# Where a square root is guarded against zero: from a maximum on the vector engine to the bias of the square root on ScalarE, in the recurrent gate of a hybrid decoder step

## The chip, the core and the metric

The kernel runs on one core of a Trainium2 chip. The core has engines that run their own instruction streams side by side and meet at semaphores: TensorE (PE in the rows; PEld is its weight load), VectorE (DVE), ScalarE (ACT), GpSimd (POOL) and SyncE (SP), which issues DMA transfers; ACT and POOL issue transfers too. The metric is the device time of one execution in microseconds; lower is better.

## The reference

One step of a decoder with one trunk layer over 592 tokens: 16 learned tokens and 512 prompt tokens of one sequence, and 8 new tokens of each of 8 running sequences, with 1024 channels. The layer has a gated linear recurrence and a gated linear attention side by side, merges them, and ends in a product-key expert layer. What matters here is the recurrence:

```
r = sigmoid(x @ wa + ba);  i = sigmoid(x @ wx + bx)        # x: the convolved input
log_a = -8 * r * softplus(-lam)
a = exp(log_a)
u = sqrt(-expm1(2 * log_a)) * (i * x)
h[t] = a[t] * h[t-1] + u[t]
ya = gelu(ga) * h
```

The kernel computes -expm1(2 log_a) as (1 + a*a) * tanh(-log_a), which is the same number: (1 + a*a) * (1 - a*a) / (1 + a*a). It can be zero where r is tiny, so the argument of the square root is guarded from below with 2 to the power -100.

## The kernel before

Channels lie on the 128 partitions, in 8 tiles, and tokens along the free dimension. The big products run on TensorE with each operand split into a high and a low part (fp32r), and three products per weight tile: high by high, high by low and low by high. A weight tile is loaded by SP into one of four buffers, then POOL rounds it (w_hi, L436) and subtracts (w_lo, L439). POOL may begin with tile n when tile n-2 has been multiplied (`tile_done`), so POOL moves at TensorE's pace.

The trunk's stages follow each other on TensorE: queries, keys, values, the recurrence's input, gates for the merge, then the stage of this change. It has 8 iterations, one per channel tile k. In each, TensorE multiplies the convolved input with the two block-diagonal gate weights (L683) and then two weight tiles (`tile`, L512), one for ga and one for a gate of the later merge.

In iteration k ACT does the following, in this order: the first tap of the convolution for k+1 (L932, L934), the two sigmoids (L968, L969), exp (L971) and tanh (L972) for a and the guarded argument, gelu of ga (L981), the rounding of the previous ya (L957), the square root (L985), and the sigmoid of the second weight tile, which it stores to device memory (L886, L888). Functions of different tables are preceded by a table load.

DVE does, in iteration k: the other taps for k+1 (L1348, L1352), i times x (L1393), a times a (L1397), the argument (L1398), the guard (L1399), the low part of the previous ya (L1385), a times h0 (L1405), the product with the square root (L1407), three small steps, the scan of the recurrence (L1410), copies of the last states (L1412, L1413) and the product with gelu (L1416), which is ya. `link` makes DVE wait on its own semaphore `dve_step` between an instruction and one that reads what it wrote. `w2_done` tells ACT that the argument of the square root stands; `sq2_done` tells DVE that the root does.

Behind the stage TensorE multiplies ya's high and low parts (L512 with y_hi, y_lo), its first product waiting for each low part (`ylo_done`). ACT then loads back the stored gates, zsa behind the rounding of the last ya, and sr behind the last low part; DVE multiplies TensorE's products with zsa (L1425), normalises the attention's output (L1432, L1435) and multiplies it with sr (L1440). The order on each engine is the order in which the code is written.

Of the kernel before, what the change touches and what calls it, by code (L numbers as in the profile page):

```python
# [27 lines left out]
ALU = mybir.AluOpType  # L28
ACT = mybir.ActivationFunctionType
# [75 lines left out]
def build(nc, xT, trunk, up, down, cols, masks, ident, reset, segmask, iota, wgl, wg, gates, keys, conv0, h0,  # L105
          gla0, a_dram, g_dram, s_dram, yT, conv_out, h_out, gla_p, gla_s):
    def sem(name):
        return nc.semaphore(name).__enter__()
# [12 lines left out]
    def at(name, shape, dt, off):  # L121
        return nc.alloc_sbuf_tensor_at(name, shape, dt, offset=base + off)
# [7 lines left out]
    small = at("small", [P, 64], F32, o_const + 512)  # L130
# [37 lines left out]
            for i in range(SB)]  # L168
# [28 lines left out]
    rr, ii, aa = ([at(f"{name}{i}", [P, T], F32, (r7 + 2368, r7 + 23040)[i] + j * 2368) for i in range(2)]  # L197
                  for j, name in enumerate(("rr", "ii", "aa")))
# [9 lines left out]
    hh = rstd  # L208
# [62 lines left out]
    def pair(p):  # L271
        return ps[:, 2 * p:2 * p + 2, 0:H2]

    def opair(p):
        return ps[:, 2 * p:2 * p + 2, 0:HO]

    def halves(ap):
        return ap.rearrange("p (a b) -> p a b", a=2)
# [11 lines left out]
    def xc(k):  # L290

        return xpad[:, k - 1, 0:T] if k else xc0[:, :]

    def c_(name, k=0):
        j = COLS[name] + k
        return col[:, j:j + 1]
# [31 lines left out]
    tap0, conv_done, gates_done, ri_done, ae_done, w2_done, sq2_done, ya_done, yhi_done, ylo_done = (  # L328
        sem(n) for n in ("tap0", "conv_done", "gates_done", "ri_done", "ae_done", "w2_done", "sq2_done", "ya_done",
                         "yhi_done", "ylo_done"))  # L330
# [17 lines left out]
    with blk as b:  # L348
# [447 lines left out]
        def _(act):  # L796
            A = nc.scalar.activation
# [14 lines left out]
                act.sem_inc(a_stored[j], 16)  # L812

            epsc = small[:, 40:41]

            def norm(r, raw):
                t0 = META if r else 0
                for k in range(KT):
                    if r == 0:
                        act.wait_ge(xg_done, k + 1)  # L820
                        A(xg_hi[:, k, :], hn_raw[:, k, :], ACT.Copy).then_inc(xg_hi_done, 1)
                    elif r == 1:
                        act.wait_ge(xg_done, KT + k + 1)
                        A(h_hi[:, k, META:], xg2[:, k, :], ACT.Copy).then_inc(xg_hi_done, 1)
                    if r:
                        act.wait_ge(sq_used, KT + k)
                    elif k > 3:
                        act.wait_ge(sq_used, k - 3)
                    A((sq if r else sq0[k % 4])[:, t0:], x[:, k, t0:], ACT.Square).then_inc(sq_done, 1)
                mean_root(r)  # L830
                for k in range(KT):
                    act.wait_ge(nrm_done, 8 * r + k + 1)
                    A((n_hi if r else h_hi)[:, k, :], raw[:, k, :], ACT.Copy).then_inc(hi_done, 1)
# [47 lines left out]
            def to_dram(n, slot, func):  # L881

                act.wait_ge(tile_done, n + 1)
                if slot:
                    act.wait_ge(sig_stored, 16 * slot)
                A(halves(stg[:, :]), opair(n % 2), func).then_inc(pair_free[n % 2], 1)  # L886
                act.wait_ge(pair_free[n % 2], n // 2 + 2)
                act.dma_start(s_dram[slot, :, :], stg[:, :]).then_inc(sig_stored, 16)  # L888
# [42 lines left out]
            def first_tap(k):  # L931
                A(xc(k)[:, 0:TP], xpad[:, k, 3:3 + TP], ACT.Identity, bias=c_("cb", k), scale=c_("cw3", k)  # L932
                  ).then_inc(tap0, 1)
                A(xc(k)[:, TP:].rearrange("p (s c) -> p s c", s=NSEQ),  # L934
                  xpad[:, k, 3 + TP:].rearrange("p (s c) -> p s c", s=NSEQ)[:, :, 3:],
                  ACT.Identity, bias=c_("cb", k), scale=c_("cw3", k)).then_inc(tap0, 1)
# [18 lines left out]
            def round_ya(k):  # L955
                act.wait_ge(ya_done, k + 1)
                A(y_hi[:, k, :], ga[:, k % 2, :], ACT.Copy).then_inc(yhi_done, 1)  # L957

            for k in range(KT):
                if k < KT - 1:  # L960
                    act.wait_ge(conv_kept, 1)
                    act.wait_ge(conv_done, 2 * k + 2)
                    first_tap(k + 1)
                act.wait_ge(gates_done, k + 1)
                if k > 1:
                    act.wait_ge(w2_done, 1 + 3 * (k - 1))
                b2 = k % 2
                A(halves(rr[b2][:, :]), pair(2), ACT.Sigmoid, bias=c_("ba", k)).then_inc(ri_done, 1)  # L968
                A(halves(ii[b2][:, :]), pair(3), ACT.Sigmoid, bias=c_("bx", k)).then_inc(ri_done, 1)  # L969
                act.wait_ge(ri_done, 2 * k + 2)  # L970
                A(aa[b2][:, :], rr[b2][:, :], ACT.Exp, scale=small[:, k:k + 1]).then_inc(ae_done, 1)  # L971
                A(rr[b2][:, :], rr[b2][:, :], ACT.Tanh, scale=small[:, 8 + k:9 + k]).then_inc(ae_done, 1)  # L972
                n = N_GZ + 2 * k
                act.wait_ge(tile_done, n + 1)
                if k == 0:
                    act.wait_ge(glap_out, 16)
                    for i in range(SB):
                        act.wait_ge(gla_out[i], 16 * (NSEQ // SB))
                if k > 1:
                    act.wait_ge(ylo_done, k - 1)  # L980
                A(halves(ga[:, b2, :]), opair(0), ACT.Gelu).then_inc(pair_free[0], 1)  # L981
                if k:
                    round_ya(k - 1)
                act.wait_ge(w2_done, 1 + 3 * k + 1)
                A(rr[b2][:, :], rr[b2][:, :], ACT.Sqrt).then_inc(sq2_done, 1)  # L985
                to_dram(n + 1, 2 * KT + k, ACT.Sigmoid)
            round_ya(KT - 1)

# [153 lines left out]
        def _(dve):  # L1142
            V = nc.vector
            n_step = [0]

            def link(ins):

                n_step[0] += 1
                ins.then_inc(dve_step, 1)
                dve.wait_ge(dve_step, n_step[0])  # L1150

            V.memset(small[:, 40:41], EPS)
            V.memset(ones[:, :], 1.0).then_inc(ones_set, 1)

            def squares(r, k):
# [227 lines left out]
            def low_ya(k):  # L1383
                dve.wait_ge(yhi_done, k + 1)
                V.tensor_tensor(y_lo[:, k, :], ga[:, k % 2, :], f(y_hi[:, k, :]), ALU.subtract).then_inc(ylo_done, 1)  # L1385

            for k in range(KT):
                r_, i_, a_ = rr[k % 2], ii[k % 2], aa[k % 2]
                if k < KT - 1:
                    taps(k + 1)  # L1390
                dve.wait_ge(ri_done, 2 * k + 2)
                dve.wait_ge(conv_done, 2 * k + 2)
                link(V.tensor_tensor(i_[:, :], i_[:, :], xc(k), ALU.mult))  # L1393
                dve.wait_ge(ae_done, 2 * k + 2)
                if k:
                    dve.wait_ge(ya_done, k)
                link(V.tensor_tensor(hh[:, :], a_[:, :], a_[:, :], ALU.mult))  # L1397
                link(V.scalar_tensor_tensor(r_[:, :], hh[:, :], 1.0, r_[:, :], ALU.add, ALU.mult))  # L1398
                V.tensor_scalar(r_[:, :], r_[:, :], 2.0 ** -100, None, ALU.max).then_inc(w2_done, 1)  # L1399
                if k:  # L1400
                    low_ya(k - 1)

                as_ = a_[:, TP:].rearrange("p (s c) -> p s c", s=NSEQ)[:, :, 0]
                us_ = i_[:, TP:].rearrange("p (s c) -> p s c", s=NSEQ)[:, :, 0]
                link(V.tensor_tensor(h0sb[:, k, :], h0sb[:, k, :], as_, ALU.mult))  # L1405
                dve.wait_ge(sq2_done, k + 1)
                link(V.tensor_tensor(i_[:, :], i_[:, :], r_[:, :], ALU.mult))  # L1407
                link(V.tensor_tensor(us_, us_, h0sb[:, k, :], ALU.add))
                link(V.memset(as_, 0.0))
                V.tensor_tensor_scan(hh[:, :], a_[:, :], i_[:, :], 0.0, ALU.mult, ALU.add).then_inc(w2_done, 1)  # L1410
                dve.wait_ge(w2_done, 1 + 3 * k + 2)
                V.tensor_copy(hfin[:, k, 0:1], hh[:, TP - 1:TP])  # L1412
                V.tensor_copy(hfin[:, k, 1:], hh[:, TP:].rearrange("p (s c) -> p s c", s=NSEQ)[:, :, DEC - 1]  # L1413
                              ).then_inc(w2_done, 1)
                dve.wait_ge(pair_free[0], (N_GZ + 2 * k) // 2 + 2)
                V.tensor_tensor(ga[:, k % 2, :], ga[:, k % 2, :], hh[:, META:], ALU.mult).then_inc(ya_done, 1)  # L1416
# [444 lines left out]
```

## Time and profile before

| | |
|---|---|
| median of 3 timed runs | 2300.59 us (2299.52 to 2300.61) |
| profiled execution | 2296.65 us, span 2294.8 us |
| TensorE busy | 2240.9 us, 98% |
| DVE busy | 1504.3 us, 66% |
| ACT busy | 650.1 us, 28% |
| POOL busy | 1233.2 us, 54% |
| mean granted clock of TensorE | 0.982 |

The span reaches from the first to the last instruction of the profiled execution; its own time has 1.85 us more around it. Busy time of an engine includes the time in which an instruction has started and is held up by something outside it. A row of the timeline gives the start, the duration, engine, line, operation, what is written and read, and in brackets the idle time of that engine before it and what ended it. The granted clock is a share of TensorE's full 2.4 GHz; 0.5 is its other level of 1.2 GHz.

### The profile page before, as it was taken

Reading aid. Unit: us, or ns where it says so; the run is one execution under the profiler, and the core shown is the slowest. Engines: PE = TensorE matmul, PEld = TensorE weight load, DVE = VectorE, ACT = ScalarE, POOL = GpSimd, SP = SyncE. Lnnn points to the kernel's source line nnn. Section 1 sums busy time; section 2 is a strip of 40 time slices with the busy share of each in tenths; the row PEclk is TensorE's granted clock in tenths of the full one; section 3 lists DMA queues with packets and bytes.
Section 4 is the critical chain, followed back from the end, with each engine's and each line's share of the span. In section 5 each row is a group of like instructions: output and inputs, shape, how many; then the busy total and the mean of one; then the engine's idle time right before and its main releaser. Section 6 shows DMA issues by size and latency. Waiting matters only on the chain.

```text
span 2294.8 us, 39553 instructions
## 1 busy us (share of the span) xinstructions
PE 2240.9 (98%) x14908; PEld 2168.8 (95%) x14908; DVE 1504.3 (66%) x3515; ACT 650.1 (28%) x815; POOL 1233.2 (54%) x929
## 2 busy tenths in 40 slices
PE   8999999999999999999999999999999999999997
PEld 7899998898999999999999999999999999999996
DVE  7431733597857468678887888521367787777777
ACT  3211421475111001223223232322332323232322
POOL 4444341155455446478777777773045565555551
PEclk9999998799999999999999999999999999999998
DMA  6345345356899756775444444443698989898973
GB/s 208 106 145 162 116 145 165 125 168 207 285 321 299 260 158 206 218 214 154 129 129 130 129 129 129 129 130 131 229 360 277 354 294 340 299 346 298 344 231 122
DMA packets 294803, 477.54 MB, mean 208 GB/s; under 512 B 32928, under 2 KB 206112, under 8 KB 292400
## 3 DMA queue, kind: packets, MB, share of 16 engines
q1 hardware_dynamic: 203008, 285.84, 39.3%
q10 hardware_dynamic: 54832, 123.04, 14.4%
q0 software_dynamic: 36864, 67.45, 8.8%
q8 instruction: 50, 0.82, 0.1%
q14 instruction: 49, 0.40, 0.1%
HBM read 394.59 MB, written 148.75 MB: 237 GB/s over the span
## 4 chain that ended last, share of the span: by engine, by line
PE 87%; DVE 9%; DMA 1%; issue 1%; ACT 1%; ACTq 0%; DVEq 0%; SPq 0%; POOL 0%; POOLq 0%
PE ps L512 55%; PE ps L762 26%; PE ps L669 1%; PE ps L614 1%; PE ps L718 1%; DMA sr<-sig_scratch 1%; PE ps L661 1%; DVE xpad L1348 1%; DVE rstd L1432 0%; DVE rstd L1410 0%; PE ps L639 0%; DVE rr L1398 0%; PE ps L551 0%; DVE rr L1399 0%; DVE xpad L1352 0%
## 5 line engine op out<-in xcount | busy, mean ns | idle before, releaser
L1517 DVE TENSOR_TENSOR w_lo<-w_raw,w_hi 128x1024 fp32r<-128x1024 f32 x242 | 296.5, 1225 | 395.4 <-ACT w_hi L1037 393.6
L457 POOL DMA_INDIRECT gate_table<-g_sum,g_idx x384 | 415.8, 1083 | 148.6 <-issue 125.7
L1037 ACT ACTIVATE w_hi<-w_raw 128x1024 fp32r<-128x1024 f32 x242 | 256.4, 1060 | 817.4 <-PE ps L512 527.5
L512 PE MATMUL ps<-n_hi,w_lo 128*128 128x288 f32 x2048 | 438.6, 294 | 0.0
L512 PE MATMUL ps<-n_hi,w_hi 128*128 128x288 f32 x2048 | 435.9, 294 | 0.3 <-POOL w_lo L439 0.3
L512 PE MATMUL ps<-n_lo,w_hi 128*128 128x288 f32 x2048 | 435.1, 293 | 0.0
L436 POOL TENSOR_SCALAR w_hi<-w_raw 128x1024 fp32r<-128x1024 f32 x110 | 128.5, 1169 | 501.3 <-issue 371.6
L762 PE MATMUL ps<-c_hi,w_lo 128*128 128x448 f32 x1024 | 371.7, 363 | 0.0
L762 PE MATMUL ps<-c_lo,w_hi 128*128 128x448 f32 x1024 | 371.1, 362 | 0.0
L762 PE MATMUL ps<-c_hi,w_hi 128*128 128x448 f32 x1024 | 368.9, 360 | 1.0 <-issue 0.8
L512 PEld LDWEIGHTS ps<-n_hi,w_hi 128*128 128x128 f32 x2048 | 329.4, 187 | 0.7 <-POOL w_lo L439 0.6
L512 PEld LDWEIGHTS ps<-n_hi,w_lo 128*128 128x128 f32 x2048 | 327.2, 188 | 0.0
L512 PEld LDWEIGHTS ps<-n_lo,w_hi 128*128 128x128 f32 x2048 | 327.2, 188 | 0.0
L464 POOL DMA_INDIRECT v_buf<-value_rows,v_idx x128 | 166.3, 1299 | 297.7 <-DVE v_sum L1726 180.6
L439 POOL TENSOR_TENSOR w_lo<-w_raw,w_hi 128x1024 fp32r<-128x1024 f32 x110 | 288.2, 2620 | 9.2
L512 PE MATMUL ps<-h_hi,w_hi 128*128 128x288 f32 (+1 forms) x1024 | 226.7, 303 | 1.6 <-ACT rstd L837 1.3
L512 PE MATMUL ps<-h_lo,w_hi 128*128 128x288 f32 (+1 forms) x1024 | 222.2, 299 | 0.0
L512 PE MATMUL ps<-h_hi,w_lo 128*128 128x288 f32 (+1 forms) x1024 | 220.8, 297 | 0.0
L762 PEld LDWEIGHTS ps<-c_lo,w_hi 128*128 128x128 f32 x1024 | 192.3, 188 | 15.0
L762 PEld LDWEIGHTS ps<-c_hi,w_hi 128*128 128x128 f32 x1024 | 191.5, 187 | 15.0 <-issue 1.0
L762 PEld LDWEIGHTS ps<-c_hi,w_lo 128*128 128x128 f32 x1024 | 192.3, 188 | 10.0
L470 POOL DMA_INDIRECT s_act<-act_scratch,a_idx x128 | 172.1, 1344 | 41.3 <-issue 38.7
(281 smaller groups left out, 3255.0 us busy)
## 6 DMA issues: line engine op xcount, KB each, us to landing
value_rows<-in_down SPq DMA_DIRECT2D x128, 512.0 KB, 5.6
w_raw<-in_up SPq DMA_DIRECT2D x128, 512.0 KB
w_raw<-in_down SPq DMA_DIRECT2D x128, 512.0 KB
w_raw<-in_trunk SPq DMA_DIRECT2D x96, 512.0 KB
act_scratch<-ast ACTq DMA_DIRECT2D x128, 288.0 KB, 2.2
gate_table<-zeros SPq DMA_DIRECT2D x32, 896.0 KB, 8.0
c_act<-act_scratch ACTq DMA_DIRECT2D x16, 1792.0 KB, 17.2
c_gate<-gate_table ACTq DMA_DIRECT2D x16, 1792.0 KB, 21.7
```

What stands on the lines that cost most here:

```text
L436: nc.gpsimd.tensor_scalar(w_hi[j % 2][:, :, :], w_raw[j][:, :, :], 1.0, 1.0, ALU.mult, ALU.mult).then_inc(w_hi_done, 1)
L439: nc.gpsimd.tensor_tensor(w_lo[j % 2][:, :, :], w_raw[j][:, :, :], f(w_hi[j % 2][:, :, :]), ALU.subtract).then_inc(w_split, 1)
L457: nc.gpsimd.indirect_dma_start(g_cells, bass.IndirectOffsetOnAxis(ap=idx, axis=0), gate, None).then_inc(scattered, 16)
L464: nc.gpsimd.indirect_dma_start(v_buf[m % VB][:, :], None, v_table, bass.IndirectOffsetOnAxis(ap=v_idx[:, m:m + 1], axis=0)).then_inc(v_in[ ...
L470: nc.gpsimd.indirect_dma_start(s_act[:, m:m + 1], None, a_table, bass.IndirectOffsetOnAxis(ap=a_idx[:, m:m + 1], axis=0)).then_inc(s_act_i ...
L512: last = nc.tensor.matmul(ps[:, 2 * p + a, 0:w], wt[:, k, :], act[:, k, t0 + a * w:t0 + (a + 1) * w], start=k == 0 and part == 0, stop=k = ...
L614: last = nc.tensor.matmul(ps[0:w, 4 + turn % 4, h * P:h * P + w], z[:, zk, c * P:c * P + w], z[:, h, c * P:c * P + w], start=True, stop=True)
L661: last = nc.tensor.matmul(ps[:, 4, g * 64 + s * DEC:g * 64 + (s + 1) * DEC], st_s[s % SB][:, h, d * P:(d + 1) * P], qk[:, h, t0:t0 + DEC], ...
L669: last = nc.tensor.matmul(ps[:, 7 - hp, (h % 2) * DV:(h % 2 + 1) * DV], k_seg[0:LAST, h * DK:(h + 1) * DK], v_nat[0:LAST, CT - 1, h * DV:( ...
L762: last = nc.tensor.matmul(ps[:, d, 0:TD], wt[:, k, :], rows[:, k, :], start=begin and k == 0 and part == 0, stop=end and k == KT - 1 and p ...
L1037: A(w_hi[j % 2][:, :, :], w_raw[j][:, :, :], ACT.Copy).then_inc(d_hi_done, 1)
L1517: V.tensor_tensor(w_lo[j % 2][:, :, :], w_raw[j][:, :, :], f(w_hi[j % 2][:, :, :]), ALU.subtract).then_inc(d_lo_done, 1)
```

## The change

The maximum with 2 to the power -100 on DVE (L1399) is taken out. The instruction before it (L1398) gives the semaphore `w2_done` instead, and DVE no longer waits on its own semaphore behind it. The square root on ACT (L985) gets 2 to the power -100 as its bias, read from a column of the tile `small`, which DVE sets once at the start of the kernel.

```diff
--- before.py
+++ after.py
@@ -812,6 +812,7 @@
                 act.sem_inc(a_stored[j], 16)
 
             epsc = small[:, 40:41]
+            tiny = small[:, 41:42]
 
             def norm(r, raw):
                 t0 = META if r else 0
@@ -982,7 +983,7 @@
                 if k:
                     round_ya(k - 1)
                 act.wait_ge(w2_done, 1 + 3 * k + 1)
-                A(rr[b2][:, :], rr[b2][:, :], ACT.Sqrt).then_inc(sq2_done, 1)
+                A(rr[b2][:, :], rr[b2][:, :], ACT.Sqrt, bias=tiny).then_inc(sq2_done, 1)
                 to_dram(n + 1, 2 * KT + k, ACT.Sigmoid)
             round_ya(KT - 1)
 
@@ -1150,6 +1151,7 @@
                 dve.wait_ge(dve_step, n_step[0])
 
             V.memset(small[:, 40:41], EPS)
+            V.memset(small[:, 41:42], 2.0 ** -100)
             V.memset(ones[:, :], 1.0).then_inc(ones_set, 1)
 
             def squares(r, k):
@@ -1395,8 +1397,7 @@
                 if k:
                     dve.wait_ge(ya_done, k)
                 link(V.tensor_tensor(hh[:, :], a_[:, :], a_[:, :], ALU.mult))
-                link(V.scalar_tensor_tensor(r_[:, :], hh[:, :], 1.0, r_[:, :], ALU.add, ALU.mult))
-                V.tensor_scalar(r_[:, :], r_[:, :], 2.0 ** -100, None, ALU.max).then_inc(w2_done, 1)
+                V.scalar_tensor_tensor(r_[:, :], hh[:, :], 1.0, r_[:, :], ALU.add, ALU.mult).then_inc(w2_done, 1)
                 if k:
                     low_ya(k - 1)
 
```

On DVE, an iteration of the stage (the first with a previous ya) stood so before; `rr` holds the argument of the square root, `rstd` is here a scratch row, `y_lo` the low part of the previous ya:

```order
L1393 TENSOR_TENSOR ii_116<-ii_116,xpad 128x592
L1397 TENSOR_TENSOR rstd<-aa_118 128x592
L1398 SCALAR_TENSOR_TENSOR rr_114<-rstd,rr_114 128x592
L1399 TENSOR_SCALAR rr_114<-rr_114 128x592
L1385 TENSOR_TENSOR y_lo<-ga,y_hi 128x576
L1405 TENSOR_TENSOR h0sb<-h0sb,aa_118 128x8
L1407 TENSOR_TENSOR ii_116<-ii_116,rr_114 128x592
L1408 TENSOR_TENSOR ii_116<-ii_116,h0sb 128x8
L1409 MEMSET aa_118 128x8
```

and stands so now, with line numbers of the changed kernel (two higher up to L1398, one higher from L1405):

```order
L1395 TENSOR_TENSOR ii_116<-ii_116,xpad 128x592
L1399 TENSOR_TENSOR rstd<-aa_118 128x592
L1400 SCALAR_TENSOR_TENSOR rr_114<-rstd,rr_114 128x592
L1387 TENSOR_TENSOR y_lo<-ga,y_hi 128x576
L1406 TENSOR_TENSOR h0sb<-h0sb,aa_118 128x8
L1408 TENSOR_TENSOR ii_116<-ii_116,rr_114 128x592
L1409 TENSOR_TENSOR ii_116<-ii_116,h0sb 128x8
L1410 MEMSET aa_118 128x8
```

One row has gone, the maximum on `rr`; the low part of ya follows the argument directly, and nothing else has moved.

On ACT, the same iteration from gelu to the stored gate, before:

```order
L981 ACTIVATE ga<-ps 128x576
L957 ACTIVATE y_hi<-ga 128x576
L985 ACT_TABLE_LOAD
L985 ACTIVATE rr_114<-rr_114 128x592
L886 ACT_TABLE_LOAD
L886 ACTIVATE stg<-ps 128x576
```

and now, with line numbers one higher:

```order
L982 ACTIVATE ga<-ps 128x576
L958 ACTIVATE y_hi<-ga 128x576
L986 ACT_TABLE_LOAD
L986 ACTIVATE rr_114<-rr_114,small 128x592
L887 ACT_TABLE_LOAD
L887 ACTIVATE stg<-ps 128x576
```

No row moved; the square root reads one operand more, the column of `small`.

## Rows read from the trace of the kernel before

**Rows 1.** The page, chain that ended last: share of the span by engine.
```profile
PE 87%; DVE 9%; DMA 1%; issue 1%; ACT 1%; ACTq 0%; DVEq 0%; SPq 0%; POOL 0%; POOLq 0%
```

**Rows 2.** Waits of TensorE, whole span: us in total, times, longest.
```profile
PE ps L512 <- DVE mix L1425: 4.0, 2, 3.1
PE ps L512 <- DVE y_lo L1385: 3.7, 1, 3.7
```

**Rows 3.** Timeline of DVE, iteration 0: start us, us, instruction, [idle before].
```profile
443.28 1.55 DVE L1407 TENSOR_TENSOR ii<-ii,rr 128x592 f32<-128x592 f32 x1 [2.64 <-ACT rr L985]
```

**Rows 4.** Busy time by engine in the stage (order: PE, PEld, DVE, ACT, POOL).
```profile
449.20:557.60 108.40, 106.73 (x760) 103.21 (x758) 105.56 (x126) 79.16 (x94) 57.80 (x29) 1.00 0.53 161
```

**Rows 5.** Groups by line, DVE, 430 to 560: busy us, mean ns.
```profile
L1399 DVE TENSOR_SCALAR rr<-rr 128x592 f32<-128x592 f32 x8 | 9.4, 1171 | 0.3
```

**Rows 6.** Timeline of DVE, iteration 7.
```profile
549.76 0.77 DVE L1398 SCALAR_TENSOR_TENSOR rr<-rstd,rr 128x592 f32<-128x592 f32 x1
550.57 0.47 DVE L1399 TENSOR_SCALAR rr<-rr 128x592 f32<-128x592 f32 x1
550.96 1.59 DVE L1385 TENSOR_TENSOR y_lo<-ga,y_hi 128x576 fp32r<-128x576 f32 x1
...
554.88 0.78 DVE L1407 TENSOR_TENSOR ii<-ii,rr 128x592 f32<-128x592 f32 x1
...
556.04 1.39 DVE L1410 TENSOR_TENSOR_SCAN rstd<-aa,ii 128x592 f32<-128x592 f32 x1
...
559.11 0.76 DVE L1385 TENSOR_TENSOR y_lo<-ga,y_hi 128x576 fp32r<-128x576 f32 x1 [0.75 <-ACT y_hi L957]
```

**Rows 7.** Timeline of DVE, iteration 5.
```profile
522.73 2.55 DVE L1399 TENSOR_SCALAR rr<-rr 128x592 f32<-128x592 f32 x1
```

**Rows 8.** Timeline of POOL in the stage.
```profile
440.66 1.06 POOL L436 TENSOR_SCALAR w_hi<-w_raw 128x1024 fp32r<-128x1024 f32 x1 [38.99 <-issue]
441.80 2.40 POOL L439 TENSOR_TENSOR w_lo<-w_raw,w_hi 128x1024 fp32r<-128x1024 f32 x1
...
522.15 2.79 POOL L439 TENSOR_TENSOR w_lo<-w_raw,w_hi 128x1024 fp32r<-128x1024 f32 x1
...
550.66 1.29 POOL L436 TENSOR_SCALAR w_hi<-w_raw 128x1024 fp32r<-128x1024 f32 x1 [2.37 <-issue]
552.03 2.78 POOL L439 TENSOR_TENSOR w_lo<-w_raw,w_hi 128x1024 fp32r<-128x1024 f32 x1
```

**Rows 9.** Timeline of ACT, iteration 7 and behind it.
```profile
552.19 0.70 ACT L985 ACTIVATE rr<-rr 128x592 f32<-128x592 f32 x1
...
558.46 0.38 ACTq L992 DMA_DIRECT2D zsa<-sig_scratch  x1
...
559.90 0.38 ACTq L992 DMA_DIRECT2D sr<-sig_scratch  x1
```

**Rows 10.** Groups by line and shape, ACT, 430 to 560.
```profile
L972 ACT ACTIVATE rr<-rr,small 128x592 f32<-128x592 f32 x8 | 6.2, 776 | 0.0
...
L985 ACT ACTIVATE rr<-rr 128x592 f32<-128x592 f32 x8 | 5.6, 700 | 19.8 <-DVE rr L1399 19.7
```

**Rows 11.** Timeline of PE: the three waits of 556 to 613.
```profile
559.92 0.85 PE L512 MATMUL ps<-y_hi,w_hi 128*128 128x288 f32 x2 [3.73 <-DVE y_lo L1385]
...
571.64 0.53 PE L512 MATMUL ps<-y_hi,w_hi 128*128 128x288 f32 x2 [0.88 <-DVE mix L1425]
...
612.50 0.53 PE L512 MATMUL ps<-y_hi,w_hi 128*128 128x288 f32 x2 [3.07 <-DVE mix L1425]
```

**Rows 12.** Busy time by engine, then PEclk, DMA share, GB/s.
```profile
560.00:564.00 4.00, 4.00 (x19) 4.00 (x20) 0.00 (x0) 0.22 (x1) 2.00 (x2) 0.60 0.81 199
612.00:614.00 2.00, 1.50 (x11) 1.50 (x12) 2.00 (x2) 0.00 (x0) 2.00 (x1) 1.00 1.02 367
```

**Rows 13.** Timeline of DVE behind the stage.
```profile
570.82 1.42 DVE L1425 TENSOR_TENSOR mix<-ps,zsa 128x576 f32<-128x576 f32 x2 [10.95 <-DMA zsa<-sig_scratch]
...
579.01 3.97 DVE L1440 TENSOR_TENSOR o<-o,sr 128x576 f32<-128x576 f32 x2 [1.52 <-DMA sr<-sig_scratch]
```

## The prediction

> **What bounds the kernel now.** I read the chain that ended last first, then what TensorE waits for, then the stretch in which the changed instructions stand, then single instructions there. The chain is TensorE for 87% of the span [rows 1], so an edit on VectorE (DVE) counts only where TensorE waits for DVE. In the whole execution there are two such places behind the recurrent stage: 3.7 us until the last low part of ya (L1385), and 4.0 us in two pieces, the longer 3.1, until the products of the merge (L1425) [rows 2].
>
> The eight iterations of the recurrent gate run from 430 to 560 us. Iteration 0 is not DVE's: its maximum (L1399) is done long before the square root, and the next instruction of DVE, L1407, waits another 2.64 us for ScalarE (ACT) [rows 3]. From iteration 1 on it is otherwise: between 449.2 and 557.6 DVE shows 105.56 of 108.40 us busy, that is 97%, and TensorE 106.73 [rows 4]. So both are full here, and DVE, which ends later, sets the wait of 3.73 us at 559.92 [rows 11].
>
> DVE's busy time is not all work. L1399 takes 9.4 us in eight instructions, 1171 ns on average [rows 5], yet in iteration 7 the same shape takes 0.47 [rows 6]. In iteration 5 it takes 2.55: it starts at 522.73, and GpSimd's (POOL's) subtraction for the low weights, L439, runs from 522.15 to 524.94; L1399 ends 0.34 behind it [rows 7, 8]. So most of the 9.4 us is blocked time beside POOL. L439 alone takes 2.40, the rounding L436 before it 1.06, and from the start of the one to the end of the other there are 441.80 + 2.40 - 440.66 = 3.54 us [rows 8]; such a pair comes with each weight tile, two per iteration, when TensorE has ended a tile (L436's helper waits for that).
>
> **The change part by part.** *The maximum goes from DVE.* Where nothing blocks, L1398 starts at 549.76 and L1385 at 550.96, 1.20 apart with L1399 between [rows 6]. Without it L1385 follows L1398 directly, with no wait on DVE's own semaphore between: L1398 takes 0.77, and in the same rows L1399 (0.47 long) was followed 0.39 behind its start, an overlap of 0.08, so the distance becomes 0.69 and the saving is 0.51. The square root is released at the end of L1398 and is ready after 0.70, while L1385 and L1405 stand on DVE, so the saving holds up to L1407. Iteration 0 saves nothing at the end (above). Iterations 1 to 6 save up to 6 x 0.51 = 3.1 us ahead of the last one, whose own saving makes 3.6.
>
> *Where it is blocked, the block stays.* In iteration 5, when L1399 is gone, L439 is still held from 522.15 to 524.94, and L1385 waits in its place. The time from 522.73 to 525.28 is not won; what is won is the 0.34 us in which L1399 itself worked behind the block, or, where L1385 slips into the seam between L436 and L439 and pushes L439 back, about as much. So 0.34 to 0.51 in each iteration, about 2.0 to 3.1 before the last.
>
> The Trainium skill, "SBUF — State Buffer", section "Who interferes with whom", says that a DVE instruction with two SBUF inputs fully blocks against a GpSimd instruction that reads SBUF, as does one in the two-port mode that a maximum like this can enter. The blocked instruction of iteration 5 agrees. By that rule a naive sum of 9.4 us is wrong and the 0.34 to 0.51 above stand, since L1385 and L1398 have two inputs each.
>
> *What is late next: the last pair.* POOL's last pair of the stage starts at 550.66, when TensorE has ended a tile, and ends at 552.03 + 2.78 = 554.81; L1407 of iteration 7 starts at 554.88, right behind it, and the scan L1410 at 556.04 [rows 6, 8]. TensorE does not wait anywhere before, so the pair's start does not move. Undisturbed it would end at 550.66 + 3.54 = 554.20, so what stands behind it can start at most 0.68 earlier. To get the scan ahead of the pair it would have to start 556.04 - 550.66 = 5.4 us earlier, and only 3.6 are to be had. A middle way, L1407 in the seam of the pair at about 552.0, needs the square root to be ready (now 552.19 + 0.70 = 552.89) [rows 9] 0.9 earlier; L1407 then pushes L439 to about 552.0 + 0.78 + 2.40 = 555.2 with the scan behind it, again 0.8 earlier than now. So of some 3 us the end of the stage gets 0.0 to 0.9; I take 0.6, near the undisturbed pair.
>
> *The bias on the square root.* Before, L985 has constants for scale and bias and takes 700 ns; the tanh on the same shape with its scale from SBUF takes 776 [rows 10]. That bounds the new operand at 0 to 0.08 us each, 0.6 for eight, all of it on the path only where L1407 waits for the square root and not for POOL. In the last iteration POOL's pair ends 1.9 us behind the square root, so I take 0. The Trainium skill, "ScalarE: Activation LUTs", section "What ACT_TABLE_LOAD costs", gives about 93 ns for each pointer operand; the row shows 76, and by 93 the eight would cost 0.7. The table load ahead of each square root stays.
>
> *The new memset* is one column on DVE ahead of everything, when the inputs have not landed; nothing waits there.
>
> *From the end of the stage to the end of the kernel.* The last L1385 comes 0.6 earlier, at 558.5; TensorE's wait shrinks from 3.73 to 3.1. It may also keep its clock: after 3.73 us of idling the mean granted clock from 560 to 564 was 0.60, which lost 4 x (1 - 0.60) = 1.6 us; after the wait of 3.07 at 612.50 it shows 1.00 [rows 11, 12]. But those 1.6 us go to the next wait: DVE's first product L1425 stands behind the load of zsa, landed at 570.8 after DVE idled 10.95 [rows 13], and TensorE waits 0.88 for it [rows 11]. That load is issued on ACT at 558.46, behind the rounding of the last ya, and the one of sr at 559.90, behind the last L1385 [rows 9]; both move by the 0.6. DVE works from sr (579.01) [rows 13] to TensorE's wait at 612.50. So TensorE arrives there by 0.6 earlier, waits again about 3.1, and carries 0.6 to the end.
>
> Sum against the profiled execution: 2296.65 (span 2294.8 and 1.85 around it) - 0.6 = 2296.05. That execution lies 3.9 us under the median of the timed ones, 2300.59; the same 0.6 off the median gives 2300.0, which I predict.
>
> **The rivals.** *Blocked time goes with the instruction* (faster): if POOL's block does not pass to the next instruction, iterations 1 to 7 win 9.4 - 0.5 = 8.9 us and the scan gets ahead of the last pair. TensorE then saves its 3.73 and the 1.6 of clock, 5.3, and the later waits (0.88 + 3.07) at most the rest: 2291.7 to 2295.3. The share of L1399 in the busy time speaks for it, iteration 5 against it.
>
> *One more block behind the stage* (slower): from 572 to 612 DVE again works beside POOL, whose pairs move with TensorE, while DVE moves with sr's landing. At 579.01 the two L1440 behind sr took 3.97 [rows 13], where two of this shape take about 1.5 by L1385 at 559.11 [rows 6]. If the shift by 0.6 puts one more L439 on DVE before 612.50, that costs 2.40; TensorE's wait there becomes 3.07 + 2.4 = 5.5, longer than the 3.73 that cost the clock, so 1.6 more: 2.4 + 1.6 - 0.6 = 3.4 slower, 2304.0. It decides from a wait of some 3.7, that is 0.6 more than now. A shift of tenths leaves the pattern as it is, which speaks against it.
>
> *Nothing arrives*: the pair at 550.66 is stretched by other instructions of DVE as now, or the dearer square roots take the 0.6: 2300.6.
>
> **How the numbers follow.** Forecast 0.72, blocked time wins 0.07, one more block 0.11, nothing 0.10. From no change a measurement of this kernel tells about 0.2%, 4.6 us. Faster by that needs under 2296.0: the first rival, most of it, 0.06. Slower by that needs above 2305.2: the tail of the second, 0.04. The rest, 0.90, is within. The range 2297.0 to 2303.0 holds forecast and nothing, with the 1.1 us by which the timed runs differ, and the bounds of 0.0 to 3.6 of the stage's saving; it leaves out the first rival and half of the second.
>
> **What would show it.** In the profile after: L1399 gone, DVE's sum over the stage lower by less than 9.4, with L1398, L1385 and L1405 longer in its place; the last POOL pair again at about 550.7; the last L1407 behind it at 554.2 to 554.9; TensorE's wait for y_lo at about 3.1 and the clock after it near 1.00, then a longer wait for L1425 at 570. The prediction is wrong if the last scan starts before POOL's pair, if TensorE's wait for y_lo falls under 2 us, or if the wait near 612 grows beyond 3.7.

## The result and the profile after

The changed kernel takes 2294.91 us (median of 22 runs, 2292.03 to 2301.97); the kernel before, timed beside it, 2299.19 (22 runs, 2293.54 to 2303.03). The ratio is 0.9985 with an interval of [0.9978, 0.9992]: 3.4 us faster (1.8 to 5.1). Forecast were 2300.0 us, a gain of 0.6, and a range that ended at 2297.0. Of the 5.1 us between forecast and median, 1.4 lie in the kernel before, which came out lower than in its three first runs; the other 3.7 are what the medians gained beyond the forecast. The prediction was wrong: the gain is real, and by the ratio more than five times what was forecast.

The page after, the chain that ended last, and the waits of TensorE after it:

```profile
PE 92%; DVE 5%; DMA 1%; ACT 1%; issue 1%; ACTq 0%; DVEq 0%; SPq 0%; POOL 0%; POOLq 0%
```

```profile
PE ps L512 <- DVE mix L1426: 5.8, 2, 3.1
```

Against [rows 1] and [rows 2]: DVE went from 9% of the chain to 5%, and the wait of 3.7 us for y_lo is not shorter but gone. The wait for the products of the merge grew from 4.0 to 5.8. The profiled executions are 2296.65 before and 2294.25 after.

DVE's last iteration in the timeline of the changed kernel (start, duration, engine, line, operation; in brackets the idle time before it and what ended it):

```profile
543.68 1.50 DVE L1400 SCALAR_TENSOR_TENSOR rr<-rstd,rr 128x592 f32<-128x592 f32 x1
545.11 2.94 DVE L1387 TENSOR_TENSOR y_lo<-ga,y_hi 128x576 fp32r<-128x576 f32 x1
...
548.17 0.78 DVE L1408 TENSOR_TENSOR ii<-ii,rr 128x592 f32<-128x592 f32 x1
...
549.33 1.39 DVE L1411 TENSOR_TENSOR_SCAN rstd<-aa,ii 128x592 f32<-128x592 f32 x1
...
550.83 0.76 DVE L1414 COPY hfin<-rstd 128x8 f32<-128x8 f32 x1
...
553.01 2.12 DVE L1387 TENSOR_TENSOR y_lo<-ga,y_hi 128x576 fp32r<-128x576 f32 x1 [0.75 <-ACT y_hi L958]
```

and POOL's last pair of the stage in the same timeline:

```profile
549.81 1.76 POOL L436 TENSOR_SCALAR w_hi<-w_raw 128x1024 fp32r<-128x1024 f32 x1 [2.37 <-issue]
...
551.65 2.86 POOL L439 TENSOR_TENSOR w_lo<-w_raw,w_hi 128x1024 fp32r<-128x1024 f32 x1
```

The last scan starts at 549.33, 0.48 ahead of the pair that was to hold it [rows 6, 8]. The pair is no longer in front of the scan; it now lengthens two instructions behind it, the copy (0.76 where it takes 0.16 alone) and the last low part (2.12 for 0.76).

The rounding of the last ya on ACT and the load of zsa behind it, before:

```profile
558.39 0.68 ACT L957 ACTIVATE y_hi<-ga 128x576 fp32r<-128x576 f32 x1 [3.54 <-DVE ga L1416]
```

The same after, and the store that ACT waits for there, from the chain of 545 to 580:

```profile
550.34 0.33 ACTq L889 DMA_DIRECT2D sig_scratch<-stg  x1
552.29 0.69 ACT L958 ACTIVATE y_hi<-ga 128x576 fp32r<-128x576 f32 x1 [1.98 <-DVE ga L1417]
554.47 0.38 ACTq L993 DMA_DIRECT2D zsa<-sig_scratch  x1
...
555.16 0.38 ACTq L993 DMA_DIRECT2D sr<-sig_scratch  x1
```

```profile
550.34 4.11 DMA sig_scratch<-stg
```

Before, zsa was issued 0.07 behind the start of that rounding (558.39 to 558.46 [rows 9]). Now the rounding starts at 552.29, but zsa is issued only at 554.47, 2.18 behind, when the store of the last gate has landed (550.34 + 4.11 = 554.45). So 2.1 us of what the stage won do not reach the load. What follows on DVE, on TensorE, and in its granted clock (the column behind the five engines' busy times):

```profile
566.44 1.42 DVE L1426 TENSOR_TENSOR mix<-ps,zsa 128x576 f32<-128x576 f32 x2 [11.31 <-DMA zsa<-sig_scratch]
...
575.19 3.63 DVE L1441 TENSOR_TENSOR o<-o,sr 128x576 f32<-128x576 f32 x2 [2.08 <-DMA sr<-sig_scratch]
```

```profile
567.25 0.54 PE L512 MATMUL ps<-y_hi,w_hi 128*128 128x288 f32 x2 [2.72 <-DVE mix L1426]
...
608.13 0.85 PE L512 MATMUL ps<-y_hi,w_hi 128*128 128x288 f32 x2 [3.07 <-DVE mix L1426]
```

```profile
608.00:612.00 4.00, 3.87 (x16) 3.87 (x17) 4.00 (x5) 0.00 (x0) 1.62 (x1) 0.50 1.03 363
612.00:616.00 4.00, 4.00 (x25) 4.00 (x24) 0.91 (x2) 0.00 (x0) 0.00 (x0) 0.74 1.04 404
```

TensorE waits 2.72 for zsa's product where it waited 0.88 [rows 11], and 3.07 again at the second place. Before, the clock fell at 560 and held at 612 [rows 12]; after, it stays at full speed behind the wait of 2.72 and falls with the one of 3.07.

### The profile page after: what moved, and what is told of

It is laid out like the page before. It is cut to its first block, busy times and chain, and to the rows that moved or that the text cites. A ratio compares the mean times of both kernels' runs of the same rounds, so it can differ in the third digit from the quotient of the medians.

```text
span 2292.5 us, 39546 instructions
## 1 busy us (share of the span) xinstructions
PE 2240.8 (98%) x14908; PEld 2169.2 (95%) x14908; DVE 1498.1 (65%) x3508; ACT 651.0 (28%) x815; POOL 1233.0 (54%) x929
## 4 chain that ended last, share of the span: by engine, by line
PE 92%; DVE 5%; DMA 1%; ACT 1%; issue 1%; ACTq 0%; DVEq 0%; SPq 0%; POOL 0%; POOLq 0%
PE ps L512 59%; PE ps L762 26%; PE ps L669 1%; PE ps L614 1%; DMA sr<-sig_scratch 1%; PE ps L718 1%; PE ps L683 1%; PE ps L661 1%; DVE rstd L1433 0%; PE ps L639 0%; PE ps L551 0%; PE ps L575 0%; DVE o L1441 0%; DVE h_lo L1171 0%; DVE attn L1269 0%
## 5 line engine op out<-in xcount | busy, mean ns | idle before, releaser
L464 POOL DMA_INDIRECT v_buf<-value_rows,v_idx x128 | 166.1, 1298 | 298.4 <-DVE v_sum L1727 181.4
L439 POOL TENSOR_TENSOR w_lo<-w_raw,w_hi 128x1024 fp32r<-128x1024 f32 x110 | 289.7, 2633 | 9.2
```

Source lines behind the costliest of these rows:

```text
L439: nc.gpsimd.tensor_tensor(w_lo[j % 2][:, :, :], w_raw[j][:, :, :], f(w_hi[j % 2][:, :, :]), ALU.subtract).then_inc(w_split, 1)
L464: nc.gpsimd.indirect_dma_start(v_buf[m % VB][:, :], None, v_table, bass.IndirectOffsetOnAxis(ap=v_idx[:, m:m + 1], axis=0)).then_inc(v_in[ ...
```

## The experiments

Whole times of one kernel range over 10 us, with the mean granted clock that each execution got along the way (the changed kernel took 2301.97 at 0.978 and 2292.34 at 0.982). So beside ratios, stretches inside one profile are compared, all counted from the first tap of the convolution that DVE does in iteration 1. **S** ends where the last scan starts, **E** where the last low part of ya ends, **R** where TensorE goes on after its second wait for the merge, **M** where DVE starts its last product L1425 of the merge. The **hold** of an instruction is what it takes above the shortest one of its line and shape in the stretch.

| kernel | ratio to before, interval | S | E | TensorE's wait for y_lo | M |
|---|---|---|---|---|---|
| before | | 106.82 | 110.65 | 3.73 | 169.9 |
| before, once more | one run | 106.79 | 110.62 | 3.69 | 169.6 |
| after | 0.9985 [0.9978, 0.9992] | 100.39 | 106.19 | none | 168.5 |
| after, once more | one run | 100.39 | 106.18 | none | 168.6 |
| after, a third time | one run | 100.33 | 106.12 | none | 164.2 |
| maximum gone, no bias | 0.9983 [0.9975, 0.9992] | 100.24 | 106.02 | none | 166.2 |
| maximum and bias | 1.0003 [0.9994, 1.0013] | 107.41 | 111.24 | 3.43 | 172.1 |
| maximum twice | 1.0018 [1.0009, 1.0026] | 109.99 | 113.82 | 4.04 | 174.1 |
| maximum of 8 columns | 1.0000 [0.9991, 1.0009] | 102.38 | 108.34 | 2.17 | 167.7 |
| after, two maxima in iteration 7 | 0.9997 [0.9987, 1.0007] | 102.12 | 108.08 | 1.91 | 167.8 |
| POOL's work cut, before | 0.9979 [0.9968, 0.9989] | 99.83 | 105.62 | none | 167.4 |
| POOL's work cut, after | 0.9980 [0.9969, 0.9990] | 99.85 | 105.64 | none | 167.6 |
| before, sr loaded early | 0.9986 [0.9977, 0.9995] | 106.77 | 110.6 | 3.65 | 166.1 |
| after, sr loaded early | 0.9978 [0.9969, 0.9988] | 100.39 | 106.17 | none | 161.8 |

S and E of one kernel come out again within 0.07, so tenths can be read there. S fell by 6.43 and E by 4.46, where some 3.6 us of instructions went. The theories for that: one, each us taken from DVE is worth 1.8 (6.43 over 3.6), since POOL's holds stretch whatever DVE does; two, work counts once, and the scan meets one pair fewer besides; three, not the maximum but the dropped wait on DVE's own semaphore pays. Theory A, later, says that all of it hangs on POOL's holds; its rival, that DVE's own length sets the stage.

**The parts by themselves.** First the removal without the bias, then the bias without the removal.

```diff
-                A(rr[b2][:, :], rr[b2][:, :], ACT.Sqrt, bias=tiny).then_inc(sq2_done, 1)
+                A(rr[b2][:, :], rr[b2][:, :], ACT.Sqrt).then_inc(sq2_done, 1)
```

> The maximum is gone and the square root has no bias: the removal alone. S is the time from the first tap of iteration 1 on DVE to the start of the last scan: 106.8 us before, 100.4 after. If the removal alone makes the gain (theories 1 and 2 alike), S is 100.4 within 0.7, the square root takes 0.70 instead of 0.79, and the ratio to the kernel before is 0.998 to 0.999. If the bias had a part in the gain, S is above 102.

```diff
-                A(rr[b2][:, :], rr[b2][:, :], ACT.Sqrt).then_inc(sq2_done, 1)
+                A(rr[b2][:, :], rr[b2][:, :], ACT.Sqrt, bias=tiny).then_inc(sq2_done, 1)
```

> The maximum stays on DVE and the square root has its bias as well: the bias alone. S 106.8 to 107.8 (before 106.8): eight square roots 0.09 us longer, which DVE waits for only where POOL does not hold it. TensorE's wait for the last low part of ya 3.7 to 4.7; ratio 1.0000 to 1.0006.

The removal alone gives 0.9983 with E at 106.02, the bias alone 1.0003 with E 0.59 later than before. So the whole gain is the removal's; the bias costs the stage 0.17 beside it (106.19 against 106.02), as the dearer square root can. With the bias alone TensorE waits 3.43 for y_lo, less than the 3.7 to 4.7 expected; 1.4 us more fall on a wait for a gate product ahead of it.

**How a us counts.** The maximum done twice (in the kernel before), and the maximum over 8 columns with its wait on DVE's own semaphore kept (in the changed kernel).

```diff
                 link(V.scalar_tensor_tensor(r_[:, :], hh[:, :], 1.0, r_[:, :], ALU.add, ALU.mult))
+                link(V.tensor_scalar(r_[:, :], r_[:, :], 2.0 ** -100, None, ALU.max))
                 V.tensor_scalar(r_[:, :], r_[:, :], 2.0 ** -100, None, ALU.max).then_inc(w2_done, 1)
```

> The kernel before with the maximum done twice, 0.41 to 0.51 us more work of DVE per iteration. Theory 1 (POOL's pairs come at TensorE's pace, so a longer iteration of DVE takes in more of them; each us of DVE's work moves the end by 1.8 us): S 106.8 + 7 x 0.45 x 1.8 = 112.5, TensorE's wait for the last low part 3.7 + 5.7 = 9.4, ratio 1.0025. Theory 2 (work counts once; the after kernel only slipped ahead of the last pair): S 106.8 + 3.2 = 110.0, wait 6.9, ratio 1.0014.

```diff
-                V.scalar_tensor_tensor(r_[:, :], hh[:, :], 1.0, r_[:, :], ALU.add, ALU.mult).then_inc(w2_done, 1)
+                link(V.scalar_tensor_tensor(r_[:, :], hh[:, :], 1.0, r_[:, :], ALU.add, ALU.mult))
+                V.tensor_scalar(r_[:, 0:8], r_[:, 0:8], 2.0 ** -100, None, ALU.max).then_inc(w2_done, 1)
```

> As the kernel after, but with a maximum over 8 of 592 columns where the whole one stood, and with DVE's wait on its own semaphore ahead of it: the step is kept, its length goes (the other columns are guarded by the bias alone). The maximum takes about 0.17 us, the saving is about 0.27 us per iteration. Theory 1: S 106.8 - 7 x 0.27 x 1.8 = 103.4, ratio 0.9990. Theory 2: S 104.9, ratio 0.9992 to 0.9997. If the dropped wait of DVE on itself made the gain (theory 3): S 106.8, ratio 1.0000.

Waits of TensorE with the maximum done twice:

```profile
PE ps L512 <- DVE y_lo L1385: 4.0, 1, 4.0
PE ps L512 <- DVE mix L1426: 3.1, 1, 3.1
PE ps L683 <- DVE xpad L1352: 2.8, 2, 1.4
```

S and E rise by 3.17. Where nothing holds them, the two maxima start 0.50 apart (476.00 and 476.50), so 7 x 0.50 = 3.5 us of work were added: a factor of 0.9, not 1.8, and theory one falls. Of the wait of 6.9 that theory two gave, 4.0 came at y_lo; another 2.8 came earlier, at two gate products (the third row). The maximum of 8 columns takes 0.17 where nothing holds it and gains 2.31 of E, with the wait on the own semaphore still there: theory three falls as the main cause. That rests on E alone. The whole time, 1.0000 [0.9991, 1.0009], is what theory three gave, and its interval holds theory two's figures too. S, at 102.38, lies below all three theories' figures, since it ends ahead of a hold that E takes in: the scan is held, as the timelines of DVE and POOL in its last iteration show:

```profile
554.50 3.52 DVE L1412 TENSOR_TENSOR_SCAN rstd<-aa,ii 128x592 f32<-128x592 f32 x1
```

```profile
554.38 2.40 POOL L439 TENSOR_TENSOR w_lo<-w_raw,w_hi 128x1024 fp32r<-128x1024 f32 x1
```

The scan, 1.39 alone, takes 3.52: it comes 0.12 behind the start of L439.

**Is it POOL?** In both kernels POOL splits only the first of eight blocks of each weight tile of this stage, so its holds nearly vanish; TensorE's work stays.

```diff
-            with pool.Fori(1, N_CLEAR // 4 - 1) as i:
+            with pool.Fori(1, N_GZ // 4) as i:
+                for j in range(4):
+                    split(j, i * 4 + j)
+            with pool.Fori(N_GZ // 4, N_PA // 4) as i:
+                for j in range(4):
+                    split(j, i * 4 + j, nk=1)
+            with pool.Fori(N_PA // 4, N_CLEAR // 4 - 1) as i:
```

> The kernel before, but POOL splits only the first of the eight blocks of each of the 16 weight tiles of the stage (the other seven keep what an earlier tile left, so the products of these tiles are not the reference's); POOL's pair falls from 3.54 us to about 0.6. E is the time from the first tap of iteration 1 on DVE to the end of the last low part of ya: 110.65 us before, 106.19 after. If DVE's time in the stage is POOL's block (theory A): DVE's iterations fall to TensorE's pace, 14.7 us, E falls to 102 to 104, TensorE's wait for the last low part goes. If DVE is held by something else (theory B): iterations stay at 15.5 or more and E above 107.

> The kernel after with the same cut of POOL's work. Theory A: the removal is worth nothing where DVE keeps TensorE's pace: E within 0.7 of that of the run beside it, the times of both within 0.05%. Theory B: E 3 to 4.5 lower than in the run beside it, as between before and after.

Groups of DVE by line in the kernel before with POOL's work cut (busy us, mean ns; L1405 is the maximum, L1391 the low part):

```profile
L1391 DVE TENSOR_TENSOR y_lo<-ga,y_hi 128x576 fp32r<-128x576 f32 x8 | 7.4, 929 | 8.4 <-ACT y_hi L963 8.4
...
L1405 DVE TENSOR_SCALAR rr<-rr 128x592 f32<-128x592 f32 x8 | 3.8, 469 | 0.3
```

The maximum falls from a mean of 1171 ns [rows 5] to 469, and with it all value of its removal: S and E agree within 0.02 with and without it, iterations 2 to 6 take 14.7 in both, at TensorE's pace, and the ratios are 0.9979 and 0.9980, each within 0.001. So the maximum costs time only because POOL's holds have made DVE late: theory A. E came out at 105.62, though, outside the 102 to 104 that theory A gave: the pairs for the tiles behind the stage are not cut, and in the last iteration they hold a times h0 by 2.21, a copy by 0.61 and the last low part by 1.36. Beside the changed kernel, with all of POOL's work, this E is only 0.57 lower: what the removal wins and what POOL's silence wins are in the main the same 4.5 us, not two gains. The Trainium skill, "SBUF — State Buffer", section "Who interferes with whom", has a DVE instruction with two SBUF inputs fully blocked by a GpSimd instruction that reads SBUF. The scan above agrees, 3.52 beside L439 for 1.39.

**What holds the gain back behind the stage.** The load of sr is issued in iteration 7 already, behind the rounding of the ya before, and zsa no longer waits for the last gate's store (the wait moves to the next load). Done in both kernels.

```diff
+                if k == KT - 1:
+                    act.wait_ge(gates_done, KT)
+                    act.wait_ge(w2_done, 1 + 3 * k)
+                    from_dram(sr, KT, sr_in)
...
-            act.wait_ge(sig_stored, 16 * 3 * KT)
...
-            act.wait_ge(ylo_done, KT)
-            from_dram(sr, KT, sr_in)
...
+            act.wait_ge(sig_stored, 16 * 3 * KT)
```

> The kernel after, with the load of sr issued in iteration 7, behind the rounding of ya of iteration 6 (nothing reads or writes its place any more), and with the load of zsa no longer waiting for the last store, which it does not read. If what holds the gain of after at 4.1 us is the chain from these loads to TensorE's waits for the merge: zsa lands at about 561 instead of 566, TensorE's waits of 2.72 and 3.07 go, with them the clock's fall at 608; ratio 0.9957 to 0.9970. If the loads share the same bandwidth and only trade places, the waits stay at 5.8 together and the ratio is that of after, 0.9985.

> The same move of the two loads in the kernel before. E stays at 110.65 and TensorE's wait for the last low part at 3.7 with the clock's fall behind it; the waits of 0.88 and 3.07 go: ratio 0.9980 to 0.9985. Beside the run before it this tells what the change is worth when the later waits are gone: 3.7 + 1.6 us, a difference of 0.0023.

Waits of TensorE, and DVE's products behind the loads, in the changed kernel with the early load:

```profile
PE ps L512 <- DVE mix L1427: 1.7, 1, 1.7
```

```profile
569.69 1.42 DVE L1427 TENSOR_TENSOR mix<-ps,zsa 128x576 f32<-128x576 f32 x2 [10.33 <-DMA zsa<-sig_scratch]
576.39 1.43 DVE L1442 TENSOR_TENSOR o<-o,sr 128x576 f32<-128x576 f32 x2
```

The first products with sr take 1.43 instead of 3.63, the second wait of 3.07 is gone, and M is 6.7 lower than in the changed kernel's first profile. The rest of the expectation missed. The load of zsa is issued 2.2 us earlier, counted from the first tap, and its product starts only 1.0 earlier, not 5; one wait of 1.74 stays. The ratio of 0.9978 lies between the two that were expected (0.9957 to 0.9970, and 0.9985). It is the best of the series together with the cut kernels', but its interval overlaps with the changed kernel's, so that it beats that one is not shown by the times.

In the kernel before, the same move went as expected: E and the wait for y_lo stay (110.6, 3.65) with the clock's fall behind it, both waits for the merge are gone, and the ratio is 0.9986, just above the 0.9980 to 0.9985 expected. Between these two kernels, which have no second wait, the change moves M by 4.3 us; the ratios differ by 0.0008 where 0.0023 was expected, and their intervals overlap.

**Is the last pair a gate?** The forecast rested on this, so the changed kernel gets 0.94 us of work in iteration 7 alone, just enough to put its scan behind the start of the pair.

```diff
+                else:
+                    link(V.scalar_tensor_tensor(r_[:, :], hh[:, :], 1.0, r_[:, :], ALU.add, ALU.mult))
+                    link(V.tensor_scalar(r_[:, :], r_[:, :], 2.0 ** -100, None, ALU.max))
+                    V.tensor_scalar(r_[:, :], r_[:, :], 2.0 ** -100, None, ALU.max).then_inc(w2_done, 1)
```

> The changed kernel, with the maximum done twice in iteration 7 alone (0.94 us of work where nothing blocks). In the changed kernel the last scan starts 0.48 us ahead of POOL's last pair; 0.94 later it falls into it. If the pair is a gate for whatever is issued inside it (the scan then runs behind 554.2, and the last low part ends 3.8 behind the scan's start as in the kernel before), E goes from 106.2 to about 109.5 and TensorE waits some 2.5 us for y_lo. If saved work simply adds up and the held time only moves between instructions, E goes to 107.1 to 107.4 and TensorE waits under 0.5 us for y_lo. The whole: 0.999 by the first, 0.9985 by the second.

Timelines of DVE and of POOL at the end of its stage:

```profile
556.21 0.95 DVE L1414 TENSOR_TENSOR ii<-ii,h0sb 128x8 f32<-128x8 f32 x1
557.23 0.07 DVE L1415 MEMSET aa<- 128x8 f32 x1
557.33 3.52 DVE L1416 TENSOR_TENSOR_SCAN rstd<-aa,ii 128x592 f32<-128x592 f32 x1
```

```profile
556.08 1.06 POOL L436 TENSOR_SCALAR w_hi<-w_raw 128x1024 fp32r<-128x1024 f32 x1 [2.44 <-issue]
557.22 2.39 POOL L439 TENSOR_TENSOR w_lo<-w_raw,w_hi 128x1024 fp32r<-128x1024 f32 x1
```

E rises by 1.89: neither the 3.3 of a gate nor the 0.9 to 1.2 of a plain sum. The pair now holds L1414 by 0.78 (0.95 for 0.17) and the scan by 2.13 (3.52 for 1.39), 2.9 together; but behind it the copy and the last low part run free, where in the changed kernel they lost 0.60 and 1.36, 1.96 together. The difference is 0.95, and 0.94 + 0.95 = 1.89; what else differs on the way comes to nothing in sum. So the pair holds DVE whichever side of the scan it falls on. Being held earlier costs about 1 us more here, not 3. The 0.94 us also bring back TensorE's wait for y_lo (1.91, between the 2.5 and the 0.5 expected), and the ratio goes to 0.9997 [0.9987, 1.0007], whose interval overlaps with the changed kernel's.

**The clock, and both kernels once more.**

> The changed kernel once more, for the clock behind its second merge wait. If the fall to the lower level behind a wait of 3.07 us belongs to the kernel, 608 to 616 shows about 0.5 and 0.74 again; if it is a matter of the single execution, it can be absent here.

> As the run before it: the changed kernel, the clock from 604 to 616. S 100.4 and E 106.2 should come out again within 0.3 in both.

> The kernel before once more: the clock behind the wait of 3.73 us near 560 (0.60 in the first profile) and behind the one of 3.07 near 612 (1.00). If the falls belong to the kernel, both come out again; S and E should be those of the first profile within 0.3.

The kernel before repeats itself: waits of 3.69, 0.64 and 3.07, and the clock down to 0.67 behind the first alone. The changed one has two courses. In its second profile all is as in the first: waits of 2.85 and 3.08, clock at 0.84, 0.50 and 0.81 from 608 to 620. In the third the clock falls behind the first of the two waits (2.66):

```profile
568.00:572.00 4.00, 1.62 (x7) 1.63 (x8) 2.44 (x3) 1.63 (x3) 1.85 (x2) 0.81 1.06 405
572.00:576.00 4.00, 4.00 (x26) 4.00 (x26) 3.96 (x3) 0.00 (x0) 0.00 (x0) 0.77 1.05 394
```

and then, on DVE and on POOL of that third profile:

```profile
577.88 1.43 DVE L1441 TENSOR_TENSOR o<-o,sr 128x576 f32<-128x576 f32 x2 [1.66 <-DMA sr<-sig_scratch]
```

```profile
578.72 1.50 POOL L436 TENSOR_SCALAR w_hi<-w_raw 128x1024 fp32r<-128x1024 f32 x1 [8.87 <-PE ps L512]
```

TensorE is later, so POOL, which waits for it, begins its pair at 578.72, and the products with sr, from 577.88, get through in 1.43 where they took 3.63. The second wait does not come at all, and M is 164.2 against 168.5 and 168.6. In every profile here the second wait of 3.07 goes with this stretch of DVE: the nine where the first products with sr took 3.6 to 4.4 have it, the five where they took 1.43 have not. That the held products bring the wait is likely by this, but no run changed them alone.

## Why the prediction missed

**What held.** TensorE's waits were the right place to look. The saving per iteration was 0.51 at most, 3.6 in all: L1387 follows L1400 by 1.43 (543.68 to 545.11), of which 1.50 - 0.77 = 0.73 is the pair's hold; the 0.70 left stands beside the 0.69 forecast. Iteration 0 saved nothing; DVE's wait there grew from 2.64 [rows 3] to 3.22. Most of the holds passed on to other instructions. From the first tap of iteration 1 to the end of the last low part, all holds of DVE add up to 42.6 us before and 40.9 after: of the 5.6 us by which the maxima were held, 3.9 came up elsewhere. Groups of DVE in the stage, before and then after:

```profile
L1385 DVE TENSOR_TENSOR y_lo<-ga,y_hi 128x576 fp32r<-128x576 f32 x8 | 11.2, 1404 | 0.7 <-ACT y_hi L957 0.7
...
L1408 DVE TENSOR_TENSOR ii<-ii,h0sb 128x8 f32<-128x8 f32 x8 | 4.3, 534 | 0.3
```

```profile
L1387 DVE TENSOR_TENSOR y_lo<-ga,y_hi 128x576 fp32r<-128x576 f32 x8 | 14.2, 1776 | 1.3 <-ACT y_hi L958 1.3
...
L1409 DVE TENSOR_TENSOR ii<-ii,h0sb 128x8 f32<-128x8 f32 x8 | 6.4, 802 | 0.3
```

The low part alone is 3.0 us longer, and the 128x8 sum 2.1; L1398, also named, is 0.7 longer, L1405 is not. All groups of DVE in that stretch add up to 123.5 us before and 117.7 after, 5.8 less and not 9.4.

**The step that failed** is "the last pair": to get ahead of it the scan "would have to start 556.04 - 550.66 = 5.4 us earlier, and only 3.6 are to be had". The 5.4 was measured from a scan that the pair itself had made late. In the timeline before, between the two rows of [rows 6] around it, stands

```profile
552.47 2.37 DVE L1405 TENSOR_TENSOR h0sb<-h0sb,aa 128x8 f32<-128x8 f32 x1
```

an instruction of 0.16; the pair held it by 2.21, and L1385 ahead of it (1.59 for 0.75) by 0.84. With these 3.05 us out, the scan lay 5.38 - 3.05 = 2.3 behind the pair's start, and by the forecast's own count 3.6 were to be had. Measured, the scan of iteration 6 already starts 2.87 earlier, so the instructions ahead of the last scan get through before the pair comes. From there on, iteration 7's own maximum gives 0.49, and ahead of its scan lie the holds of one pair (2.92) and no longer of two (5.99): 2.87 + 0.49 + 3.07 = 6.43 for S. Behind the scan the pair takes back 1.96, which leaves E's 4.46. Counted over the whole stretch, the work is 3.64 less, as the forecast had it; the holds are 1.70 less, where the forecast let the last pair take back 3.0 of the 3.6; and DVE idles 0.88 more for ACT. The run with two maxima in iteration 7 shows that even where the scan is caught again the pair takes back only 0.95.

**What followed from it.** TensorE's wait for y_lo, forecast at 3.1, is gone, and with it the low clock at 560 to 564. That "TensorE does not wait anywhere before" was off by half a us: the pair starts 0.57 earlier, counted from the first tap. Of the three signs of being wrong that it named, the first two came, and the wait near 612 did not grow. The hand-over to the next waits was seen, but not its size. The rounding of the last ya moved by 5.8 and zsa's load behind it by 3.7, held by the last gate's store, which the forecast did not have as a bound. Of the 3.73 + 1.7 + 0.5 that TensorE won, the first merge wait takes 2.72 - 0.88 = 1.84; R goes from 163.28 to 159.19, 4.1 earlier.

**What came of these 4.1.** That the clock is kept after a wait of 3.07 us, which the forecast read from [rows 12], did not carry over: in both profiles of the changed kernel that have this wait the clock fell behind it. There the fall takes back 3.4 us (0.09, 0.50 and 0.26 of three 4 us pieces from 604 on, where before the fall at 560 took 1.7), and M is 1.1 to 1.4 lower than before; in the third profile, where it falls earlier and the second wait drops out, M is 5.4 to 5.7 lower. The measured gain of 3.4 (1.8 to 5.1) lies between these two courses. That it is a mixture of them is not shown: how often each comes was not counted, and the path from M to the end of the kernel was not followed.

**The rivals.** The path of "blocked time goes with the instruction" came true: scan ahead of the pair, y_lo's wait gone. The median also lies in its 2291.7 to 2295.3, but by luck, since the kernel before came out 1.4 lower; its gain of 5.3 to 8.9 did not come (3.4, at most 5.1). Nor did its cause: most of the held time passed on, and a maximum more costs 0.45 in each iteration, not 1.2. "One more block behind the stage" had the right place; the block was already there, 3.97 behind sr [rows 13], and what can change is that it goes. The bias costs 0.09 us each, not 0.08, from the groups of ACT:

```profile
L986 ACT ACTIVATE rr<-rr,small 128x592 f32<-128x592 f32 x8 | 6.3, 792 | 8.7 <-DVE rr L1400 8.7
```

Here 792 - 700 [rows 10] = 92 ns. The Trainium skill, "ScalarE: Activation LUTs", section "What ACT_TABLE_LOAD costs", has some 93 for a pointer operand, nearer than the 76 of the tanh from which the bound was taken.

**What stays open.** What decides whether the clock falls after a wait of 2.7 to 3.1 us was not found. The whole times of the changed kernel's three profiles do not follow M: 2294.25 and 2297.78 with M at 168.5 and 168.6, and 2294.64 with 164.2.

## What to carry to other kernels

Before calling a foreign block a fixed gate, take its own holds out of the start time that is compared with it: an instruction that looks 5.4 us too late for a gap may be 2.3 too late, when the block itself made the rest. On an engine that is full and held by another, saved work counted about once here, plus or minus a part of one hold where a boundary is passed; a run with a little work added in one iteration tells more about that than any sum. And where one engine holds another, ask what the removed instruction would cost with the other engine silent: here that was nothing, and either step alone, the maximum gone or POOL's work cut, ended TensorE's wait for the last low part.

## What the runs showed of the hardware

- The price of idling is not read from the length of the wait. The clock fell after waits of 1.91 (two maxima in iteration 7), 2.17 (maximum of 8 columns), 2.66 and 3.07 (after) and 3.73 us (before), and did not after 2.72 (after), 3.07 (before), 3.08 and 3.26 us (maximum gone, no bias). Summed over 4 us pieces from 440 to 640 (4 times one less the granted clock), a profile lost 0, 1.7, 3.4 to 3.7 or 5.1 to 5.2 us. Each fall by itself lost 1.7 or 3.4 us, nothing between: 1.7 behind the 3.73 (before), 3.4 behind the 3.07 (after).
- Very short instructions of DVE are held as long as long ones: the 128x8 product took 2.37 for 0.16, a 128x8 copy 2.12 for 0.16 (two maxima in iteration 7, at 499.58). A memset of 128x8 took its 0.07 at 557.23, beside the L439 that held the scan behind it.
